# First and last tile of a two-branch encoder layer on 8 cores: another order of the work

### Which function is being tuned?

```python
def hybrid_layer(x, ...):
    h = rms_norm(x, norm1_g)
    u_a, v_a, x_b, g_a, g_b = split(h @ w_in)
    y_a = gelu(u_a) * (W_s @ layer_norm(gelu(v_a)) + b)      # blocks of 128 tokens
    y = s5(x_b)                                              # diagonal state space, carried over the tokens
    y = gelu(y); y_b = y * sigmoid(y @ w_glu + b_glu)
    x = x + (sigmoid(g_a) * (y_a @ P_A) + sigmoid(g_b) * (y_b @ P_B)) @ w_out
    h2 = rms_norm(x, norm2_g)
    return x + (silu(h2 @ w_gate) * (h2 @ w_up)) @ w_down
out = rms_norm(hybrid_layer(x, ...), norm_f_g)
```

### What was edited?

- The first tile's order on TensorE becomes a list: Y0 to Y2 stand ahead of `f5`, Y3 behind it, and the four mixes behind that; before, the mixes stood among the `f` halves and all Y behind them. The bank counts follow the same list. On VectorE the first mix leaves its place between the states of quarter 2 and 3.
- The rows of tile 1 are loaded, squared, scaled and transposed ahead of the first tile's mA instead of beside it.
- In the last tile, the gate and up products of f 0 and 1 run on 384 tokens ahead of the last transpose and on the other 128 after it. The second half of the down product runs block by block, its squares are taken in two halves, and each block is scaled right after its add.

```diff
@@ -19,6 +19,7 @@
 NTILES = 8
 ARENA_BYTES = 212800
 NRING = 5
+NSPLIT = 2
 NU = 3
 
 
@@ -42,6 +43,8 @@
 Y_AFTER = (9, 13, 17, 21)
 
 
+FIRST_ORDER = (("f", 0), ("R", 1), ("f", 1), ("R", 2), ("f", 2), ("R", 3), ("f", 3), ("f", 4), ("Y", 0), ("Y", 1),
+               ("Y", 2), ("f", 5), ("Y", 3), ("sp", 0), ("sp", 1), ("sp", 2), ("sp", 3))
 OUT_FIRST = (("wo", 0), ("wo", 1), ("wo", 2), ("n", 0), ("wo", 3), ("n", 1), ("xB", 0), ("n", 2), ("v", 0), ("n", 3),
              ("v", 1), ("v", 2), ("v", 3))
 OUT_ORDER = (("xB", 0), ("wo", 0), ("wo", 1), ("wo", 2), ("n", 0), ("wo", 3), ("n", 1), ("v", 0), ("n", 2), ("v", 1),
...
@@ -652,6 +658,14 @@
             size = SLOTS[s][1]
             sync.dma_start(out=w_d[s, :, 0:size], in_=slot(key)[:, 0:size]).then_inc(C[s], 16)
 
+        def rows_to_columns(tt):
+
+            sync.wait_ge(E_f, 24 * tt)
+            for b in range(4):
+                s, v = rows_ready(n_norm1(tt, b))
+                sync.wait_ge(s, v)
+                sync.dma_start_transpose(out=hTa[:, :, b * 128:(b + 1) * 128], in_=hb[:, b, :]).then_inc(L_hT[b], 16)
+
         for b in range(4):
             load_prev(2, b)
         for k in range(-LEAD - 1, LEAD + 1):
@@ -674,6 +688,8 @@
                 keep("wB")
                 keep("v", 0)
         chunks_in(NTILES, U_own(0))
+        for b in range(4):
+            load_x(1, b)
         keep("v", 1)
         keep("f", 1)
         keep("f", 0)
@@ -687,9 +703,11 @@
                     load(tt, "f", h)
                 for b in range(4):
                     store(tt - 1, b)
-            if tt < LAST:
+            if 0 < tt < LAST:
                 for b in range(4):
                     load_x(tt + 1, b)
+            if tt == 0:
+                rows_to_columns(1)
             def take(tt, *what):
                 if tt > 1 or tt == 1 and what not in LATE:
                     load(tt, *what)
@@ -700,12 +718,8 @@
                 if tt != 1 or half == 0:
                     take(tt, "mA", half)
                 take(tt, "mB", half)
-            if tt < LAST:
-                sync.wait_ge(E_f, 24 * tt + 24)
-                for b in range(4):
-                    s, v = rows_ready(n_norm1(tt + 1, b))
-                    sync.wait_ge(s, v)
-                    sync.dma_start_transpose(out=hTa[:, :, b * 128:(b + 1) * 128], in_=hb[:, b, :]).then_inc(L_hT[b], 16)
+            if 0 < tt < LAST:
+                rows_to_columns(tt + 1)
             if tt:
                 if tt < LAST:
                     load(tt + 1, "wB")
@@ -777,11 +791,11 @@
 
         n_rs = 0
 
-        def rsqrt(out, ms):
+        def rsqrt(out, ms, more=epsc):
 
             nonlocal n_rs
             n_rs += 1
-            g.tensor_tensor(out=out, in0=ms, in1=epsc, op=ALU.add).then_inc(P_rs, 1)
+            g.tensor_tensor(out=out, in0=ms, in1=more, op=ALU.add).then_inc(P_rs, 1)
             g.wait_ge(P_rs, n_rs)
             return g.tensor_tensor(out=out, in0=out, in1=nhalf, op=ALU.pow)
 
@@ -840,10 +854,22 @@
         cast(0, ("f", 0), ("f", 2))
         for b in range(4):
             v_rstd(0, b)
-        cast(0, ("f", 3), ("f", 4), ("f", 5), ("glu",))
+        cast(0, ("f", 3), ("f", 4), ("f", 5))
+        for b in range(4):
+            norm(n_norm1(1, b))
+        cast(0, ("glu",))
         cast(0, ("mA", 0), ("mB", 0), ("mA", 1), ("mB", 1), ("wo", 0))
         for tt in range(NTILES + 1):
-            if tt:
+            if tt == NTILES:
+                for b in range(4):
+                    g.wait_ge(A_fh, b + 1)
+                    g.tensor_tensor(out=ms_h[:, b:b + 1], in0=ms_h[:, b:b + 1], in1=epsc, op=ALU.add).then_inc(P_fh, 1)
+                for b in range(4):
+                    g.wait_ge(A_fsq, 4 * LAST + b + 1)
+                    g.wait_ge(V_out, 4 * (LAST - 1) + b + 1)
+                    g.wait_ge(P_fh, b + 1)
+                    rsqrt(rs_f[:, b:b + 1], ms_f[:, b:b + 1], ms_h[:, b:b + 1]).then_inc(P_f, 1)
+            elif tt:
                 for b in range(4):
                     g.wait_ge(A_fsq, 4 * (tt - 1) + b + 1)
                     if tt >= 2:
...
@@ -985,6 +1011,21 @@
                     t = pe.matmul(bank(key), w[:, k, i * 128:(i + 1) * 128], hTa[:, k, :], start=(k == 0), stop=(k == 7))
                 t.then_inc(E_f, 1)
 
+        def gate_or_up(kind, tt, f, t0, t1):
+
+            fc, ff = divmod(f, 4)
+            nfc = 4 if fc < 5 else 2
+            key = (kind, tt, f)
+            if t0 == 0:
+                free(key)
+                weights((kind, tt, fc))
+            w = slot((kind, tt, fc))[:, 0:nfc * 1024].rearrange("p (a b) -> p a b", b=nfc * 128)
+            for k in range(8):
+                t = pe.matmul(bank(key)[:, t0:t1], w[:, k, ff * 128:(ff + 1) * 128], hTb[:, k, t0:t1], start=(k == 0),
+                              stop=(k == 7))
+            if t1 == 512:
+                t.then_inc(E_g if kind == "g" else E_u, 1)
+
         def mix(tt, b):
             pe.wait_ge(V_nb, 4 * tt + b + 1)
             for hf in range(2):
@@ -1051,16 +1092,18 @@
         pe.wait_ge(V_s, s_prev(NTILES - 1, 3, 3))
         pe.wait_ge(L_ws, 80)
         pe.matmul(bank(("sw",)), S_f, Kst.rearrange("p g k -> p (g k)"), start=True, stop=True).then_inc(E_sw, 1)
-        for h in range(6):
-            if 1 <= h < 4:
-                R(NTILES, h, U_own(0))
-            f_half(0, h)
-            if h >= 2:
-                mix(0, h - 2)
-        pe.wait_ge(L_T, 128)
-        pe.wait_ge(A_O, 1)
-        for q in range(4):
-            Y(0, q)
+        for what, k in FIRST_ORDER:
+            if what == "R":
+                R(NTILES, k, U_own(0))
+            elif what == "f":
+                f_half(0, k)
+            elif what == "Y":
+                if k == 0:
+                    pe.wait_ge(L_T, 128)
+                    pe.wait_ge(A_O, 1)
+                Y(0, k)
+            else:
+                mix(0, k)
         glu(0)
 
 
@@ -1093,7 +1136,13 @@
                 t.then_inc(E_mB, 1)
 
             for what, b in (OUT_ORDER if tt else OUT_FIRST):
-                if what == "wo":
+                if what == "n" and (tt, b) == (LAST, 3):
+                    pe.wait_ge(A_ev, on_pe(n_norm2(LAST, 2)))
+                    for f in range(NSPLIT):
+                        for k in "gu":
+                            gate_or_up(k, tt, f, 0, 384)
+                    transpose_norm(n_norm2(tt, b))
+                elif what == "wo":
                     for h in range(2):
                         key = ("wo", tt, b, h)
                         free(key)
@@ -1115,22 +1164,8 @@
 
             pe.wait_ge(A_ev, on_pe(n_norm2(tt, 3)))
             for f in range(NF):
-                fc, ff = divmod(f, 4)
-                nfc = 4 if fc < 5 else 2
-                key = ("g", tt, f)
-                free(key)
-                weights(("g", tt, fc))
-                w = slot(("g", tt, fc))[:, 0:nfc * 1024].rearrange("p (a b) -> p a b", b=nfc * 128)
-                for k in range(8):
-                    t = pe.matmul(bank(key), w[:, k, ff * 128:(ff + 1) * 128], hTb[:, k, :], start=(k == 0), stop=(k == 7))
-                t.then_inc(E_g, 1)
-                key = ("u", tt, f)
-                free(key)
-                weights(("u", tt, fc))
-                w = slot(("u", tt, fc))[:, 0:nfc * 1024].rearrange("p (a b) -> p a b", b=nfc * 128)
-                for k in range(8):
-                    t = pe.matmul(bank(key), w[:, k, ff * 128:(ff + 1) * 128], hTb[:, k, :], start=(k == 0), stop=(k == 7))
-                t.then_inc(E_u, 1)
+                for k in "gu":
+                    gate_or_up(k, tt, f, 384 if tt == LAST and f < NSPLIT else 0, 512)
                 if tt < LAST and f in R_AFTER:
                     R(NTILES + tt + 1, R_AFTER.index(f), U_own(tt + 1))
                 if tt < LAST and f in Y_AFTER:
...
@@ -1138,6 +1173,16 @@
             for h in range(2):
                 for b in range(4):
                     free(("d", tt, h, b))
+                if (tt, h) == (LAST, 1):
+                    for i in range(3):
+                        weights(("d", tt, h, i))
+                    for b in range(4):
+                        for f in range(NF):
+                            i, fi = divmod(f, 8)
+                            t = pe.matmul(bank(("d", tt, h, b)), act[:, f, b * 128:(b + 1) * 128],
+                                          w_at(("d", tt, h, i))[:, fi, :], start=(f == 0), stop=(f == NF - 1))
+                        t.then_inc(E_dn, 1)
+                    break
                 for f in range(NF):
                     i, fi = divmod(f, 8)
                     if fi == 0:
@@ -1166,7 +1211,7 @@
                 s, v = junk_free
                 a.wait_ge(s, v)
             junk_free = done, count
-            a.activation(out=junk, in_=in_, func=AF.Square, scale=1.0 / 32.0, accum_out=accum).then_inc(done, 1)
```

(52 more changed lines are left out.)

### What does the profiler show before the change?

One profiled execution on the slowest core, in us unless ns is written; L12 is line 12 of the kernel. 1 busy time (PEld: TensorE's weight loads), 2 busy tenths in 40 slices (PEclk: granted clock), 3 DMA queues, 4 the chain that ended last, 5 costly groups with the idle time before them and its releaser, 6 DMA issues.

```text
span 2104.2 us, 33407 instructions; the slowest of 8 cores (2069.5 to 2104.2 us)
## 1 busy us (share of the span) xinstructions
PE 1929.7 (92%) x10756; PEld 923.5 (44%) x10756; DVE 1126.9 (54%) x2064; ACT 642.8 (31%) x1103; POOL 253.9 (12%) x399
## 2 busy tenths in 40 slices
PE   2597676789999999999999999999999999999897
PEld 1364332334444444444444444444444444444443
DVE  7866785345264717482557346553656174815312
ACT  6673222221324223411432142323241224113210
POOL 6662001100011001100100011000100011000001
PEclk9779798889999999999999999999999999999999
DMA  8969669698588777535663566455654574364332
GB/s 228 203 165 215 182 147 182 143 193 220 191 225 231 207 239 224 170 132 184 212 203 132 181 230 188 144 170 184 217 173 141 187 236 165 113 208 166 134 135 95
DMA packets 123223, 383.89 MB, mean 182 GB/s; under 512 B 42672, under 2 KB 67632, under 8 KB 91696
## 3 DMA queue, kind: packets, MB, share of 16 engines
q1 hardware_dynamic: 107216, 333.77, 48.6%
q0 software_dynamic: 6480, 43.26, 13.3%
q10 hardware_dynamic: 9360, 4.72, 0.8%
HBM read 359.43 MB, written 62.13 MB: 200 GB/s over the span
## 4 chain that ended last, share of the span: by engine, by line
PE 80%; DMA 10%; DVE 3%; issue 3%; ACT 3%; POOL 1%; SPq 0%; DVEq 0%; POOLq 0%; ACTq 0%
PE ps L985 15%; PE ps L1149 14%; PE ps L1132 13%; PE ps L1125 13%; PE ps L1105 5%; PE ps L1085 5%; DMA xt_d<-arena 4%; PE ps L914 3%; PE ps L922 3%; PE ps L1092 2%; DMA arena<-w_f 2%; PE ps L975 1%; DMA arena<-x_own 1%; DMA arena<-x_prev 1%; DMA w_d<-arena 1%
## 5 line engine op out<-in xcount | busy, mean ns | idle before, releaser
L985 PE MATMUL ps<-arena 128*128 128x512 bf16 x1536 | 343.9, 382 | 8.6 <-DVE arena L1659 8.2
L1132 PE MATMUL ps<-arena 128*128 128x512 bf16 x1408 | 335.5, 381 | 3.4 <-DMA arena<-w_f 3.4
L1125 PE MATMUL ps<-arena 128*128 128x512 bf16 x1408 | 336.9, 383 | 1.5 <-ACT arena L1198 1.5
L1149 PE MATMUL ps<-arena 128*128 128x512 bf16 x1408 | 305.2, 379 | 0.0
L1169 ACT ACTIVATE arena<-arena 128x1024 bf16<-128x1024 f32 x160 | 168.9, 1056 | 224.7 <-DVE arena L1796 137.5
L784 POOL TENSOR_TENSOR arena<-arena 128x1 f32<-128x1 f32 x160 | 53.7, 335 | 1519.3 <-ACT arena L1169 1330.0
L985 PEld LDWEIGHTS ps<-arena 128*128 128x128 bf16 x1536 | 149.5, 99 | 188.3 <-issue 19.4
L1400 ACT ACTIVATE arena<-ps 128x512 f32<-128x512 f32 x176 | 104.4, 597 | 407.5 <-PE ps L1125 375.7
L1132 PEld LDWEIGHTS ps<-arena 128*128 128x128 bf16 x1408 | 138.4, 98 | 172.0 <-issue 7.9
L1149 PEld LDWEIGHTS ps<-arena 128*128 128x128 bf16 x1408 | 137.3, 98 | 164.5
L1859 DVE TENSOR_TENSOR arena<-arena,ps 128x512 bf16<-128x512 f32 x176 | 119.7, 686 | 165.0 <-PE ps L1132 162.7
(11 more groups left out here) (148 smaller groups left out, 2035.4 us busy)
## 6 DMA issues: line engine op xcount, KB each, us to landing
arena<-w_d SPq DMA_DIRECT2D x184, 1024.0 KB, 6.4
arena<-w_f POOLq DMA_DIRECT2D x33, 1024.0 KB, 13.5
w_d<-arena SPq DMA_DIRECT2D x24, 1024.0 KB, 11.3
arena<-w_d SPq DMA_DIRECT2D x34, 512.0 KB, 5.1
arena<-x_prev SPq DMA_DIRECT2D x32, 512.0 KB, 8.8
arena<-x_own SPq DMA_DIRECT2D x32, 512.0 KB, 7.8
out<-arena SPq DMA_DIRECT2D x32, 512.0 KB, 2.7
arena<-w_d SPq DMA_DIRECT2D x14, 768.0 KB, 5.7
```

Source lines behind the costliest of these rows:

```text
L985: t = pe.matmul(bank(key), w[:, k, i * 128:(i + 1) * 128], hTa[:, k, :], start=(k == 0), stop=(k == 7))
L1125: t = pe.matmul(bank(key), w[:, k, ff * 128:(ff + 1) * 128], hTb[:, k, :], start=(k == 0), stop=(k == 7))
L1132: t = pe.matmul(bank(key), w[:, k, ff * 128:(ff + 1) * 128], hTb[:, k, :], start=(k == 0), stop=(k == 7))
L1149: t = pe.matmul(bank(("d", tt, h, b)), act[:, f, b * 128:(b + 1) * 128], w[:, fi, :], start=(f == 0), stop=(f == NF - 1))
```

### How long did it take before?

| what | value |
|---|---|
| time, median of 3 runs | 2096.22 us (2094.95 to 2181.97) |
| profiled execution | 2105.72 us, span of its slowest core 2104.2 us |
| spans of its cores | 2069.5 to 2104.2 us |
| granted TensorE clock, by core | 0.964 to 0.973 |
| PE busy | 1929.7 us, 92% |
| DVE, ACT, POOL busy | 54%, 31%, 12% |
| chain that ended last | PE 80%, DMA 10%, DVE 3%, issue 3%, ACT 3% |

### Faster or slower?

Faster: a run takes 0.64% less time than it did.

The changed kernel takes 2084.36 us against 2096.59 us (medians of 7 runs each). The ratio is 0.9936, 95% interval 0.9919 to 0.9952: 13.4 us faster, between 10.1 and 17.0. In two of the seven runs of either kernel some cores had a lower granted clock and the time was 2139.93 us or more; the medians contain these runs and the ratio leaves them out, so 13.4 us is not the difference of the two medians. Its profiled execution took 2081.51 us with spans of 2058.3 to 2080.0 us; the mean span of the eight cores fell from 2082.8 to 2068.7 us.

A forecast was written before the change was run, and what follows sets the result against it. The prediction took the chains at both ends of the run as the bound, with TensorE back to back between. Gains of 7, 1 and 5.5 us sum to 13.5, 2096 to 2083 us, 8 times in 10 between 2073 and 2095.

The forecast's parts named there:

- Y earlier in the first tile: First tile: moving the first mix, about 4.5 us, lets the store to y_d start near 313 instead of 322.87.
- Part of it lost again before mA: First tile, VectorE: four mixes (18 us), four scalings (5 us) and gate (3 us) put mA near 339 instead of 347.3.
- The shift of the wo cast: First tile: the 24.36 us cast moves with mA unless the first mA weights' copy holds it; 7 us gained.
- Gate and up columns ahead of the last transpose: Last tile: these columns fill idle time before the transpose but are paid again as narrow matmuls; 1 us gained.
- The end: After the last product only one block's work remains; its scaling starts near 2094.4 instead of 2099.89, 5.5 us gained.
- The other side: First tile: 2 MB of rows loaded earlier slow casts of f3 to f5 by 12 us: 2102; over 2% slower 0.03.
- The middle: Between the two ends of the run: TensorE is back to back and nothing moves.
- the first tile's term: First tile's share of the forecast sum: 7 us, counted at the cast of wo moving with mA.

### Why was the prediction right, and where it was off?

The kernel got 13.4 us faster (10.1 to 17.0), and 13.5 were forecast. Two causes carry it, and each was measured by itself. With the first tile's new order on TensorE and VectorE alone the time fell to 0.9969 of the kernel before (6.5 us); with the last tile finished block by block and its first gate and up columns done early, alone, to 0.9956 (9.2 us by the time, 7.3 us by the traces). The third part, tile 1's rows loaded and transposed earlier, gave 0.9987 (0.9966 to 1.0008) by itself, which is not clear of nothing, and inside the whole change it cost the first tile some of its gain, as the third point below shows.

In the first tile the path is: the states on VectorE, their output maps Y on TensorE, Y's trip to DRAM and back, the glu product, the gate on VectorE, mA (the first product behind the gate), and then wo, the output product, for the second half of whose weights GpSimd's queue starts a cast when the first half of mA's weights is used up.

- **Y earlier in the first tile: as forecast.** The forecast took the first mix out of VectorE's row of states and let the store to y_d start about 10 us earlier. Counted from the swap product, a small product of the starting state ahead of the first tile's `f` halves, it starts at 59.4 us instead of 69.6 on the slowest cores, and the last Y product, mean of 8 cores, 58.2 instead of 68.2 us.
- **Part of it lost again before mA: nearly the size forecast, and only half for its reason.** The forecast had mA 8 us earlier and put the loss down to VectorE, which has four mixes, four scalings and the gate behind the states now; from the end of the states these add up to 26 us, which falls some 7 us short of the start of mA that it gave; in the trace the first mix also waits 6.17 us for its product on TensorE. mA is 6.7 us earlier (85.1 against 91.8). The first half of the loss is Y's trip: its store to DRAM takes 8.4 us instead of 6.0 (means of eight cores; 8.0 to 8.5 us in all four kernels with the new order, 6.0 or 6.1 in the three with the old), and so the glu product starts only 8.2 us earlier (74.9 against 83.2). The forecast had no term for that, and what makes the store longer was not looked into. The second half is VectorE's row: on the three cores whose glu product starts at 72 to 74 us, mA follows 11 to 12 us behind it, where in the kernel before it followed 7.9 to 9.5 us behind on every core; with the scalings moved behind the gate mA starts another 2.0 us earlier in the mean.
- **The shift of the wo cast: mis-sized, 7 us counted.** The forecast let the cast move with mA "unless the copy of the first mA weights, now queued behind the transposes, holds it", and counted 7 us. At the last wo product 5.7 us were left in the mean, at the first down product 4.5. The forecast read its cast from one core, the slowest, where it took 24.36 us and held wo for 10.2 us. Over the eight cores it took 10.2 to 24.4 us, 14.6 in the mean, and wo waited for it on three of them. In the changed kernel it takes 15.8 us in the mean and wo waits for it on every core, 3.5 us in the mean; with the new order alone, rows late and copies ahead of the transposes, it took 12.5 us and wo waited 0.4 us. Two things stand behind the difference. A transpose held SyncE's queue for up to 8.69 us, and on two of eight cores the cast waited for the copy behind it, as the forecast's "unless" had it; and in the mean the cast itself was longer, with the copies that went out late beside it. Against that, the early rows took a wait of wo for VectorE off the path, 2.4 us before and 0.2 after, which the forecast did not count. With the scalings moved behind the gate and the copies ahead of the transposes again the last wo product starts 121.3 us after the swap product instead of 127.4, and the ratio to the kernel before is 0.9909 (0.9887 to 0.9932) against 0.9936 (0.9919 to 0.9952).
- **Gate and up columns ahead of the last transpose: as forecast, 1 us.** Last tile, first wo to first down product: 98.8 instead of 100.0 us. The columns do fill the idle, but TensorE's clock is low there in either kernel. Granted clock by stretch in the changed kernel (busy time of each engine, then PEclk, DMA share, GB/s), the second stretch being the narrow products:

```profile
1945.00:1953.70 8.70, 5.42 (x44) 3.04 (x42) 5.37 (x6) 5.03 (x7) 1.72 (x5) 0.95 0.58 203
1953.70:1961.80 8.10, 8.10 (x33) 4.04 (x34) 0.37 (x1) 0.00 (x0) 0.00 (x0) 0.64 0.11 42
1963.60:1970.00 6.40, 6.35 (x54) 3.90 (x55) 1.97 (x3) 2.97 (x4) 0.00 (x0) 1.00 0.00 1
```

  The 32 products of 384 columns took 8.24 us, behind idle times of 1.69 and 1.59 us; the granted clock averaged 0.64 of 2.4 GHz, part of the stretch at the lower level of 1.2 GHz. In the kernel before the full-width products after the same transposes ran at 0.53 for 6.3 us:

```profile
1974.20:1980.50 6.30, 6.27 (x16) 2.24 (x17) 0.00 (x0) 1.88 (x2) 0.00 (x0) 0.53 0.01 3
```

- **The end: as forecast, 5.5 us.** Down product to end is 45.5 us instead of 51.1 on every core, and 45.5 again with the last tile's part alone. Behind the last product only one block's add, half square, GpSimd operations and scaling are left: its scaling starts 3.0 us after the product's end instead of 8.7.
- **The other side did not come.** The forecast's strongest way to a slower kernel was that tile 1's rows, 2 MB loaded earlier, slow the casts of f3 to f5. With the rows moved alone the last Y product stays at 68.0 us after the swap product (68.2 before), and the ratio is 0.9987 (0.9966 to 1.0008).
- **The middle: as forecast.** From tile 0's down product to the last tile's wo it takes 1438.7 us before and 1438.8 after.

The nearness of 13.4 to 13.5 is in part luck: the stages that the change touches account for 4.5 + 1.2 + 5.6 = 11.3 us in the traces, and the first tile's term was 2.5 us too large there. The spread from core to core behind the wo products is larger than that (106.6 to 116.8 us from the last wo to the first down product in the changed kernel, 106.3 to 115.6 before), and the slowest core is often one that has drawn a long one; what draws it was not looked into.

### What carries over to other kernels?

When a chain gets shorter, look at the queue that serves its next link: here a transfer put ahead of four copies in SyncE's queue took back part of what the shorter chain had won, and all of the next 2 us that VectorE gave: first because a slot's refill waits for the copy, then, as it seems, because the late copies run beside the refill. A wait that stands on three cores of eight in the trace from which a forecast is made can stand on all of them afterwards, so read its length on every core. A move that is free on the engine where it is made is not free in the queue that issues it, so count the queue's order as a resource of its own. At a kernel's very end, finishing block by block instead of all blocks at once was a sum that could be read from the timeline beforehand: 5.5 us forecast, 5.6 measured, on every core.

### What did the runs show of the hardware?

Issuing a DMA transpose holds SyncE's queue: on core 1 of the changed kernel three of the four took 1.23 to 1.35 us and one 8.69 us, and the next DMA of that queue went out only behind it, while the four copies together were issued in 3.38 us. Four of the eight cores had one such transpose, of 7.7 to 8.7 us; what makes it long was not looked into. The Trainium skill, "DMA: Bandwidth & Descriptors", section "Issuing engines are not separate DMA queues", says that the time to initiate a DMA is usually small relative to the DMA itself; for these transposes, which landed in 3.3 to 11.1 us, the trace shows it is not.

Copies in SyncE's queue beside GpSimd's cast of 1 MB lengthened it: it took 17.0 us in the mean of eight cores with the copies behind the transposes, and 13.5 us with nothing changed but the copies ahead of them. In the changed kernel, with 15.8 us, the DMA engines were busy all the time in the stretch with the cast (core 1, columns as above):

```profile
345.00:363.00 18.00, 15.31 (x71) 6.62 (x68) 12.89 (x19) 0.00 (x0) 0.53 (x1) 1.00 1.00 240
```

With the copies ahead and the scalings behind the gate, the same 18 us on the same core, of which its cast takes 346.9 to 360.1, have a DMA share of 0.88:

```profile
345.00:363.00 18.00, 17.23 (x80) 7.57 (x78) 12.81 (x19) 0.00 (x0) 0.53 (x1) 1.00 0.88 210
```

By the same section of the Trainium skill, DMAs begun by different engines all end on the same 16 DMA engines and interleave there; the trace agrees, with a DMA share of 1.00 at 240 GB/s and the longer cast. The share alone does not set the length, though: counted over the cast itself it is 0.98 in the changed kernel and 0.90 with the copies ahead (means of eight cores), but 0.97 with the new order alone, where the cast took only 12.5 us.
